# Two hybrid layers in steps of a weight unit, the attention work beside the projections

**Profiler page.** How to read it: one execution, slowest core, us unless ns; L and a number is a source line. 1 busy time by engine, 2 the same in 40 slices (tenths; PEclk the granted TensorE clock), 3 DMA queues, 4 the chain that set the end, 5 groups by cost and what they waited for, 6 DMA issues and landing times. The chain is left out here.

```text
span 3713.3 us, 43898 instructions
## 1 busy us (share of the span) xinstructions
PE 3453.4 (93%) x18503; PEld 3012.2 (81%) x18503; DVE 1968.9 (53%) x2445; ACT 1587.2 (43%) x1780; POOL 0.2 (0%) x4
## 2 busy tenths in 40 slices
PE   7998999999999999999999999978889897799987
PEld 6777888888888979887888888867779776688866
DVE  5765665655644344445665665653634455444444
ACT  4544544544544333434543544544333334334432
POOL 0000000000000000000000000000000000000000
PEclk9999999999999999999999999989879998898998
DMA  5534566566654546444555555545425444353433
GB/s 198 169 114 159 189 204 196 189 206 195 198 182 150 185 147 196 154 139 158 187 189 192 187 188 192 185 155 169 157 82 168 139 147 144 113 187 105 151 106 135
DMA packets 444981, 613.45 MB, mean 165 GB/s; under 512 B 11633, under 2 KB 322999, under 8 KB 443376
## 3 DMA queue, kind: packets, MB, share of 16 engines
q1 hardware_dynamic: 441328, 604.35, 50.1%
q10 hardware_dynamic: 3456, 6.29, 0.5%
HBM read 608.45 MB, written 8.44 MB: 166 GB/s over the span
## 5 line engine op out<-in xcount | busy, mean ns | idle before, releaser
L184 DVE TENSOR_TENSOR low<-raw,high 128x2048 fp32r<-128x2048 f32 (+6 forms) x560 | 1241.7, 2220 | 1241.4 <-ACT high L176 1239.8
L176 ACT ACTIVATE high<-raw 128x2048 fp32r<-128x2048 f32 (+6 forms) x560 | 1038.5, 1858 | 1476.3 <-PE bank L203 955.4
L792 PE MATMUL bank<-h,high 128*128 128x512 f32 x2816 | 990.0, 396 | 5.9 <-PEq L384 5.9
L794 PE MATMUL bank<-h,low 128*128 128x256 f32 x2816 | 790.6, 281 | 0.0
L792 PEld LDWEIGHTS bank<-h,high 128*128 128x128 f32 x2816 | 528.9, 188 | 132.4 <-issue 6.4
L201 PE MATMUL bank<-high,h 128*128 128x512 f32 (+7 forms) x1600 | 559.6, 350 | 22.8 <-PEq L384 12.7
L203 PE MATMUL bank<-high,h 128*128 128x512 f32 (+7 forms) x1600 | 556.5, 348 | 0.0
L202 PE MATMUL bank<-low,h 128*128 128x512 f32 (+7 forms) x1600 | 556.0, 348 | 0.0
L794 PEld LDWEIGHTS bank<-h,low 128*128 128x128 f32 x2816 | 532.7, 189 | 0.2
L201 PE MATMUL bank<-high,y_high 128*128 128x512 f32 x1280 | 499.9, 391 | 8.7 <-PEq L870 8.7
L202 PE MATMUL bank<-low,y_high 128*128 128x512 f32 x1280 | 499.3, 390 | 0.0
(11 more groups left out here) (240 smaller groups left out, 2453.5 us busy)
## 6 DMA issues: line engine op xcount, KB each, us to landing
raw<-in_w_up SPq DMA_DIRECT2D x176, 1024.0 KB, 5.1
raw<-in_w_down SPq DMA_DIRECT2D x88, 1024.0 KB, 5.1
raw<-in_b_w_qkv SPq DMA_DIRECT2D x72, 1024.0 KB, 5.0
raw<-in_w_in SPq DMA_DIRECT2D x32, 1024.0 KB, 5.0
raw<-in_w_out SPq DMA_DIRECT2D x32, 1024.0 KB, 5.0
raw<-in_w_in SPq DMA_DIRECT2D x32, 820.0 KB, 4.5
raw<-in_a_w_qkv SPq DMA_DIRECT2D x24, 1024.0 KB, 5.1
raw<-in_b_w_o SPq DMA_DIRECT2D x24, 1024.0 KB, 5.1
```

The lines of the kernel that those rows point to most:

```text
L176: act.activation(c.high[u % SPLIT][:, 0:n], c.raw[u % RAW][:, 0:n], ACT.Copy).then_inc(c.w_high, 1)
L184: dve.tensor_tensor(c.low[u % RAW][:, 0:n], c.raw[u % RAW][:, 0:n], c.high[u % SPLIT][:, 0:n].bitcast(F32), ALU.subtract).then_inc(c.w_low, 1)
L792: pe.matmul(bank[:, :], wh[:, k, m * P:(m + 1) * P], c.h[:, kt, :, :].rearrange("p a n -> p (a n)"), start=kt == 0, stop=False, skip_group ...
L794: ins = pe.matmul(bank[:, 0:S], wl[:, k, m * P:(m + 1) * P], c.hh[:, kt, :], start=False, stop=kt == 15, skip_group_check=True)
```

**Timings so far.**

- median of 3 runs: 3714.45 us (3713.51 to 3718.5)
- the profiled execution: 3715.19 us, span 3713.3 us
- TensorE busy: 3453.4 us (93%)
- VectorE busy, ScalarE busy: 1968.9 us (53%), 1587.2 us (43%)
- granted TensorE clock, mean: 0.959
- the last hybrid layer: from 3093 to 3706 us of the span, 613 us
- of it, the four input projections: 93, 83, 93 and 46 us, 315 us
- of it, the output projection: 86 us
- of it, the first norm and the closing norm: 14 and 17 us
- one softmax exponential, 128x256 (ScalarE L1045): 499 ns, and 187 ns to read the sum
- one masked maximum, 128x256 (VectorE L969): 421 ns
- one weighting of a probability block, 128x256 (VectorE L994): 350 ns

**Task.**

```python
def hybrid_layer(x, pre_g, post_g, w_in, b_in, w_out, ...):
    h = rms_norm_2(x, pre_g)
    p = split_columns(h @ w_in + b_in)        # 6992 columns
    o_sb = stick_breaking_attention(p["sb_q"], p["sb_k"], p["sb_v"])
    o_nsa = native_sparse_attention(...)      # three branches a head: compressed keys, selected, window
    o_fox = forgetting_attention(q, k, v, log_sigmoid(p["fox_f"] + forget_bias))
    o_mla = latent_attention(c_q, c_kv, k_rope, ..., w_uq, w_ukv, pos)
    mix = concat([o_sb * silu(sb_gate), o_nsa * silu(nsa_gate), o_fox * silu(fox_gate), o_mla * silu(mla_gate)])
    return x + rms_norm_2(mix @ w_out, post_g)
```

**Patch.** Each hybrid layer becomes one stage of 82 steps, one for each weight unit: 66 of the input projection and 16 of the output projection. The 6992 columns are cut into 25 items. The 17 items called chan put 128 output columns on the partitions and multiply each high weight tile with the 512 columns of high and low input at once and each low weight tile with the 256 high ones. The 8 items called tok keep the tokens on the partitions, six with 258 to 288 columns and two with 512. The 24 heads and branches of attention (12 are those of the sparse attention) are scheduled at fixed steps. In a step TensorE does the attention pieces and then the unit, ScalarE makes the high part of the unit two steps on and then the attention pieces, and VectorE makes its low part and then the attention pieces. The quarter of the scores that is always masked is no longer computed (384 columns instead of 512), and the compression and the latent expansion run in steps as well. The input x is parked in HBM during the stage, and its room is used.

```diff
-PARTS = (("sb", 2048, (512,) * 4), ("nsa", 1804, (452, 452, 450, 450)),
-         ("fox", 2052, (412, 410, 410, 410, 410)), ("mla", 1088, (364, 364, 360)))
-IN_WIDTH = sum(p[1] for p in PARTS)
+SB0, NSA0, FOX0, MLA0 = 0, 2048, 3852, 5904
+HYBRID_ITEMS = (
+    Item("chan", NSA0 + 512, 256, 8), Item("tok", NSA0 + 768, 262), Item("tok", NSA0 + 1030, 262),
+    Item("tok", NSA0, 512), Item("chan", NSA0 + 1292, 256, 10), Item("chan", NSA0 + 1548, 256, 12),
+    Item("tok", MLA0, 288), Item("tok", MLA0 + 288, 288),
+    Item("chan", MLA0 + 576, 256, 14), Item("chan", MLA0 + 832, 256, 16),
+    Item("tok", SB0 + 1024, 512), Item("chan", SB0, 256, 0), Item("chan", SB0 + 512, 256, 18),
+    Item("chan", SB0 + 256, 256, 2), Item("chan", SB0 + 768, 256, 20),
+    Item("chan", SB0 + 1536, 256, 22), Item("chan", SB0 + 1792, 256, 24),
+    Item("tok", FOX0 + 1024, 258), Item("tok", FOX0 + 1282, 258),
+    Item("chan", FOX0, 256, 4), Item("chan", FOX0 + 512, 256, 26),
+    Item("chan", FOX0 + 256, 256, 6), Item("chan", FOX0 + 768, 256, 28),
+    Item("chan", FOX0 + 1540, 256, 30), Item("chan", FOX0 + 1796, 256, 32),
+)
+CHUNKS = 34
+M0, R0, F0, O0 = 18, 30, 46, 66
+OUT_ORDER = (1, 3, 0, 2)
...
-        c0 = 0
-        for _, width, cgs in PARTS:
-            by_column_group(w["w_in_2"][layer][:, c0:c0 + width], 0, KT, cgs)
-            c0 += width
-        by_column_group(w["w_out_2"][layer], 0, KT, (512,) * 4)
+        for it in HYBRID_ITEMS:
+            step = KT // it.units
+            for k in range(0, KT, step):
+                units.append(rows(w["w_in_2"][layer], k, step, it.c0, it.width))
+        for pair in range(2):
+            for q in range(4):
+                for g in range(2):
+                    units.append(rows(w["w_out_2"][layer], H2 * OUT_ORDER[q], H2, (2 * pair + g) * 512, 512))
...
+        for h in range(H2):
+            for b in range(3):
+                at = M0 - 1 + 3 * h + b
+                w = self.branch[:, :, 3 * h + (b + 1) % 3]
+                if b < 2:
+                    v0 = (128, 384)[b]
+                    heads.append(Head("soft", h, b == 0, False,
+                                      lambda qb, nk, h=h, b=b: [(q(nsa_q, h, qb), nsa_k[:, b, 0:nk])],
+                                      lambda kb, v0=v0: self.va[:, kb, v0:v0 + P], causal, at, at + 2, w))
+                else:
+                    heads.append(Head("cmp", h, False, True,
+                                      lambda qb, nk, h=h: [(q(nsa_q, h, qb), self.kc_t[:, :])],
+                                      lambda kb: self.comp[:, 1, :], None, at, at + 2, w))
+        for h in range(H2):
+            rope = slice(64 * (h % 2), 64 * (h % 2) + 64)
+            heads.append(Head("soft", H2 + h, True, True,
+                              lambda qb, nk, h=h, rope=rope: [
+                                  (q(mla_q, h, qb), mla_k[:, h, 0:nk]),
+                                  (self.qr_t[rope, h // 2, qb * P:(qb + 1) * P], self.kr_t[rope, 0:nk])],
+                              lambda kb, h=h: self.vb[:, kb, h * P:(h + 1) * P], causal, M0 + 18 + h, M0 + 20 + h))
+        for h in range(H2):
+            at = R0 + 11 + 2 * h
+            heads.append(Head("stick", 2 * H2 + h, True, True,
+                              lambda qb, nk, h=h: [(q(nsa_q, h, qb), nsa_k[:, h, 0:nk])],
+                              lambda kb, h=h: self.va[:, kb, h * P:(h + 1) * P], strict, at, at + 4))
+        for h in range(H2):
+            at = F0 + (15, 16, 18, 19)[h]
+            heads.append(Head("soft", 3 * H2 + h, True, True,
+                              lambda qb, nk, h=h: [
+                                  (q(mla_q, h, qb), mla_k[:, h, 0:nk]),
+                                  (self.c.ident[0:H2, h:h + 1].broadcast_to([H2, P]), self.ck[:, 0:nk])],
+                              lambda kb, h=h: self.vb[:, kb, h * P:(h + 1) * P], causal, at, at + 2))
...
+    def sync(self, sp):
+        c, w, layer = self.c, self.c.w, self.layer
+        sp.dma_start(self.parked_x.rearrange("(t p) d -> p t d", p=P), c.x[:, :, :]).then_inc(self.parked, 16)
+        small = [(self.tab[:, :, :, :], self.consts["rope"]), (self.cmask[:, :, :, :], self.consts["cmask"]),
...
+        for s in range(O0 + KT):
+            if s in (0, 3):
+                i = s // 3
+                src = w[("nsa_cmp_w1_k_2", "nsa_cmp_w1_v_2")[i]][layer].rearrange("(j d) m -> d j m", d=P)
+                sp.dma_start(self.w1[i], src).then_inc((self.w1_in0, self.w1_in1)[i], 16)
...
+            load_unit(c, sp, self.u0 + s + RAW)
+            if s == 15:
+                sp.wait_ge(self.product, 2)
...
+    def tensor(self, pe):
+        c = self.c
+        for s in range(O0 + KT):
+            self.pe_heads(pe, s)
+            self.pe_jobs(pe, s)
+            self.pe_compress(pe, s)
+            if s < O0:
+                self.pe_project(pe, s)
+            else:
+                self.pe_out(pe, s - O0)
+    def pe_project(self, pe, s):
+        c = self.c
+        n = max(i for i in range(len(self.first)) if self.first[i] <= s)
+        it, q = HYBRID_ITEMS[n], s - self.first[n]
+        u = self.u0 + s
+        if q == 0 and n >= 2:
+            pe.wait_ge(self.taken, 2 * (n - 1))
+        pe.wait_ge(c.w_low, u + 1)
+        wh, wl = split_view(c, u)
+        for i in range(2):
+            bank = c.bank[2 * (n % 2) + i]
+            if it.kind == "tok":
+                for k in range(4):
+                    kt = 4 * q + k
+                    ins = three(pe, bank[:, 0:it.width], c.hh[:, kt, i * P:(i + 1) * P], c.hl[:, kt, i * P:(i + 1) * P],
+                                wh[:, k, :], wl[:, k, :], kt == 0, kt == KT - 1)
+            else:
+                for k in range(8):
+                    kt = 8 * q + k
+                    pe.matmul(bank[:, :], wh[:, k, i * P:(i + 1) * P], c.h[:, kt, :, :].rearrange("p a n -> p (a n)"),
+                              start=kt == 0, stop=False, skip_group_check=True)
+                    ins = pe.matmul(bank[:, 0:S], wl[:, k, i * P:(i + 1) * P], c.hh[:, kt, :],
+                                    start=False, stop=kt == KT - 1, skip_group_check=True)
+        ins.then_inc(c.w_used, 1)
...
+    def pe_heads(self, pe, s):
+        c = self.c
+        for it in self.heads:
+            b = it.n % 2
+            if it.turn_at == s:
+                pe.wait_ge(self.weighted, it.n + 1)
+                if it.n >= 1:
+                    pe.wait_ge(self.copied, it.n)
...
+                    for block in range(3):
+                        ins = pe.transpose(bank[:, block * P:(block + 1) * P],
+                                           self.prob[:, b, block * P:(block + 1) * P], c.ident[:, :])
+                ins.then_inc(self.turned, 1)
...
+                    pe.matmul(half, it.value(0), self.prob_t[:, b, 0:S], start=it.first, stop=False,
+                              skip_group_check=True)
+                    ins = pe.matmul(half[:, P:S], it.value(1), self.prob_t[:, b, 2 * P:3 * P], start=False,
+                                    stop=it.last, skip_group_check=True)
+                ins.then_inc(self.valued, 1)
...
+            if it.score_at == s:
+                projected, turned = self.inputs_of(it.head)
+                pe.wait_ge(self.taken, projected)
+                pe.wait_ge(self.jobs_taken, turned)
+                if it.n >= 1:
+                    pe.wait_ge(self.masked, it.n)
                 for qb in range(TB):
...
+                    at, nk = it.span(qb)
+                    pairs = it.score(qb, nk)
+                    for i, (lhs, rhs) in enumerate(pairs):
+                        ins = pe.matmul(c.bank[4][:, at:at + nk], lhs, rhs, start=i == 0, stop=i == len(pairs) - 1)
+                ins.then_inc(self.scored, 1)
+    def pe_compress(self, pe, s):
+        c = self.c
+        if 5 <= s < 13:
+            i = (s - 5) // 4
+            if s == 5:
+                pe.wait_ge(self.blocks, 2)
+            if (s - 5) % 4 == 0:
+                pe.wait_ge((self.w1_in0, self.w1_in1)[i], 16)
+            j0 = (s - 5) % 4 * 8
+            for j in range(j0, j0 + 8):
+                ins = pe.matmul(c.bank[5 - i][:, 0:N_CMP], self.w1[i][:, j, :], self.blk[i][:, j, :],
+                                start=j == 0, stop=j == 31)
+            if j0 == 24:
+                ins.then_inc(self.product, 1)
...
+        def expand(lhs, n):
+            for i in range(2):
+                for k in range(n):
+                    ins = pe.matmul(bank[:, i * S:(i + 1) * S], lhs(i, k), self.lat_t[:, k if n == 3 else 3, :],
+                                    start=k == 0, stop=k == n - 1)
+            ins.then_inc(self.jobs, 1)
...
+    def scalar(self, act):
+        c = self.c
+        self.act_chain = Chain(act, self.act_own)
+        split_high(c, act, self.u0 + 1)
+        for s in range(O0 + KT):
+            n = self.item_before(s)
+            if n is not None and HYBRID_ITEMS[n].kind == "chan":
```

(267 more changed lines are left out.)

660 lines of the change are left out of this document (397 added, 263 removed).

**Forecast.** TensorE was taken to bound a layer: 293 + 86 + 82 + 31 = 492 us, plus about 37 for waits and 10 for first steps, 539 against 613. Saving 148 us for both layers gave 3567 us, range 3505 to 3635.

**Outcome.** The kernel now needs 3.6% less time.

The changed kernel takes 3582.55 us (3576.18 to 3584.25), 132 us less than before. The ratio is 0.964, with a 95% interval of 0.9623 to 0.9656.

What follows compares the result with a forecast made beforehand.

Steps and rivals of the forecast that it cites:

- The rival, less work: Masked-quarter run on the kernel before: less work is the main cause, half of the 132 us or more; no chance given.
- TensorE sets the pace in the projections: Hybrid layer's projections: TensorE bounds them; its floor for a layer is 492 us, against 613.
- the attention on it: Four attention stages of a hybrid layer: of 135 us TensorE busy time, about 82 stay on TensorE.
- The weight stream: Four projection stages of a hybrid layer: 293 us from chan and tok items, against 315 us.
- The ring: Steps with a head: engines wait in turn, 8.5 us against TensorE's 7.2 in a chan step; about 37 us added.
- Ten microseconds in the first steps: First steps of a layer: 10 us added, as 4 MB of compression weights arrive beside the stream.
- The slower outcome, 3780 us: Nearly all 82 steps: ring of waits holds, 7.5 us a step, 646 us a layer; chance of slower 0.04.
- output projection and attention at full clock: Hybrid layer: output projection stays at 86 us; attention about 82 us on TensorE, with the compression at full clock.
- The waits and the slow clock: Hybrid layer, above TensorE's floor: about 37 us for steps with a head and 10 for the first steps.
- the norms: Hybrid layer: the norms add 31 us to TensorE's floor.

**Why the prediction was right, and which terms were off.**

The prediction was 3567 us in a range of 3505 to 3635; measured were 3582.55. It forecast 148 us less and 132 came.

The words used below: a unit is one load of weights, and a step handles one. ScalarE makes its high part and VectorE its low part. A chan item has 128 output columns on the partitions and multiplies 512 and 256 columns in turn; a tok item has the tokens there, and 258 to 288 (narrow) or 512 (wide) columns.

**Main cause.** The gain comes from putting the attention beside the weight stream, so that TensorE neither idles nor drops its clock through four attention stages in each hybrid layer. In the last layer those stages took 181 us before, at mean granted clocks of 0.61, 0.72, 1.00 and 0.87. The stretch from the first to the last weight matmul had a mean clock of 0.92 before and 0.98 after, and is 66 us shorter: 24 us less idle time and 42 us less busy time.

The control: with each of the 24 sparse-attention branches put into a single step, and all work kept, the kernel took 3675.4 us against 3512.0 for the same kernel with the branches spread over steps (both with the attention work first on VectorE). Doing each of these branches within a step costs 163 us. That shows the mechanism and not its share of the 132 us, as a branch that is finished within its step exposes more than the old stages did: it costs 82 us in the last layer, where the old stage did the same branches in some 32.

The rival, less work, is small: leaving out the masked quarter of the softmax heads in the old stages took 3690.05 us, a gain of 24 us of the 132 (14 to 30 by the interval). The masked quarter of the eight stick-breaking heads was not run alone. The new shape of the projection matmuls gained nothing: 315 us a layer before, and 315 after.

The compression matmuls of the sparse attention also left a stretch at half clock. First the kernel before, then one of the eight groups that replace it in each layer:

```profile
3321.00:3356.00 35.00, 29.81 (x141) 28.66 (x140) 3.38 (x8) 2.16 (x6) 0.00 (x0) 0.55 0.28 83
3330.00:3350.00 20.00, 19.97 (x94) 19.86 (x95) 0.00 (x0) 0.18 (x1) 0.00 (x0) 0.50 0.19 54
3071.30:3073.00 1.70, 1.70 (x19) 1.70 (x17) 1.60 (x4) 0.77 (x1) 0.00 (x0) 1.00 1.02 343
```

About 35 us of stage became eight groups of 1.7 to 2.0 us, some 20 us less in each layer. This is an estimate from the traces; it was not run by itself, so what it is worth alone stays open.

**TensorE sets the pace in the projections, and the attention on it comes to 82 us a layer.** Right. With the attention work first on VectorE, TensorE idled for only 1.8 us of the last layer's stage and had 479.7 us of work. Summed from start to start in its timeline, 315 are the projection and 88 the output projection, which leaves 76 for the attention.

**The weight stream, the matmuls of the input projection, takes 293 us a layer.** Too low by 22. The rates had been taken as 10 us over the number of matmuls in a window. But a matmul lasts 0.39 us and the next starts 0.23 us after it, so a window counts those that only reach into it. Start to start, in the changed kernel:

```profile
3470.75 0.39 PE L241 MATMUL bank<-high,y_high 128*128 128x512 f32 x1
3470.98 0.39 PE L242 MATMUL bank<-low,y_high 128*128 128x512 f32 x1
3471.21 0.39 PE L243 MATMUL bank<-high,y_low 128*128 128x512 f32 x1
3471.43 0.39 PE L241 MATMUL bank<-high,y_high 128*128 128x512 f32 x1
```

That is 227 ns for 512 columns, not 217. A pair of 512 and 256 columns took 347 to 357 ns, not 333, which makes about 190 us for the 17 chan items instead of 181, and 197 with the longer step from each unit's last matmul to the next piece. The six narrow items took 24 units of about 3.1 us, 75 us instead of 70, and the two wide ones 44 instead of 42.

**The engines wait for each other in a ring in every step with a head, 37 us a layer.** The ring is the high part, the low part, then weighting, eviction, maxima and exponentials, and the next high part; it was put at 8.5 us for a chan step, against 7.2 for TensorE. The size of the term was right, and the ring was there, but not as an even cost of every such step. One turn can be read in the changed kernel just before its longest wait: from one low part at 3447.44 us to the next at 3456.17, 8.73 us. Yet most of the steps with a head show no wait of TensorE. It waited 16 times in the last layer's stage, 25.9 us in all, 13 of them in three waits (5.98, 4.19 and 2.78 us), and each of the three ended with a piece of VectorE that stood behind a low part. Another 10 us went to work at the lower clock behind the gaps, for which the prediction had no term. The 36 us in all come near 37 by luck.

The cause of these waits is the place of the low part in VectorE's order: it is needed only two steps later, and stood ahead of pieces that TensorE needed at once. With the attention work first the kernel took 3512.0 us, 70.6 less. With only the weighting ahead of the low part it took 3545.0 us, a bit more than half of that gain. The first of these runs also loosens the ring, as the low part is then made beside the exponentials of its step and one turn takes two steps. Before the eleven low parts made between 3137 and 3201 us of the changed kernel, among the sparse-attention heads, VectorE waited for ScalarE's high part each time (first two lines); before the same eleven of the reordered kernel (last line) no wait is listed:

```profile
L224 DVE TENSOR_TENSOR low<-raw,high x11: 1357/1360/2293, 3137.3 to 3200.2; 128x1152 fp32r<-128x1152 f32 x6, 128x2048 fp32r<-128x2048 f32 x5
  ACT high L216: 27.8, 11
L224 DVE TENSOR_TENSOR low<-raw,high x11: 1350/1357/2291, 3105.9 to 3157.2; 128x1152 fp32r<-128x1152 f32 x6, 128x2048 fp32r<-128x2048 f32 x5
```

So that run alone does not tell the ring from the plain delay by one low part. The run with only the weighting moved keeps low part, maxima, exponentials and high part in a ring that closes within a step, shorter only by the weighting, and TensorE's waits for the weighting went all the same. So the order on VectorE, low weights first, is a cost in this change: a kernel without it gains 202 us instead of 132.

**Ten microseconds in the first steps, for 4 MB of compression weights beside the stream.** Wrong. TensorE's wait at the first compression matmul of the last layer was 0.56 us, and it was for VectorE, not for a transfer. The units were loaded five ahead, and in the stretch of all eight groups of compression matmuls the DMA queues moved 239 GB/s with TensorE busy for 47.45 of 48 us:

```profile
3055.00:3103.00 48.00, 47.45 (x324) 44.21 (x325) 23.18 (x35) 17.34 (x14) 0.00 (x0) 0.96 0.73 239
```

**The slower outcome, 3780 us, if the ring held in nearly all 82 steps at 7.5 us each.** It did not come near. The stage lasted 516 us for 82 steps, 6.3 us a step. Its reason, attention work behind the low part, did cost time: 70.6 us over both layers, by the kernel with that order changed.

That the total came so near is in part luck, as the errors nearly cancel. For the last layer, stream, output projection and attention at full clock were 479.7 us against 461 forecast, 19 over. The waits and the slow clock were 11 under (36 against 47), and the norms 1 under (30 against 31). That makes 545.5 us against the forecast of 539.

**What to carry to other kernels.**

Work with slack and work without it share an in-order queue: put first what another engine needs soonest, even when the other piece feeds the bottleneck, if that piece is made a step or more ahead. Price a gap on TensorE by more than its length, because what follows can run at a lower clock: here 10 us came on top of 24 in a layer, and 55 on top of 108 in two layers when each sparse-attention branch was finished within its step. Take the rate of pipelined matmuls from start to start, not from a count in a short window: 46 in 10 us were read as 217 ns, and the starts are 227 ns apart.

**What the runs showed of the hardware that was not expected.**

The clock added to each stall a cost that had not been counted. Behind a wait of 5.98 us, 24 matmuls of 512 columns took 7.4 us at a mean granted clock of 0.76, against 5.7 at 1.00; for the first 3.2 us of them it was 0.50. With each sparse branch finished within its step, where the waits came to 4.5 us a branch and the longest was 7.4, the stage's mean clock was 0.94 against 1.00.

A busy TensorE is not always granted the full clock. In the kernel before, during the compression matmuls of 15 columns, it was busy for 19.97 of 20 us at a granted clock of 0.50. In the changed kernel the same matmuls ran in groups of 1.7 us between wide ones, at 1.00.
